# The last square of four norms is added on VectorE instead of being summed by TensorE as a tile of its own

## The chip, the cores and the metric

The kernel runs on one core of one Trainium2 chip. The metric is the device time of one execution in microseconds (us); lower is better. A core has TensorE (PE) for matrix products into PSUM, VectorE (DVE), ScalarE (ACT) and GpSimd (POOL) for elementwise work, and SyncE (SP), which here issues the loads of weights and the stores of the output.

## The reference

A decoder trunk of two layers on a 1024 x 1024 float32 activation `h` (1024 positions, 1024 features). Layer 0 mixes with a gated recurrence (RG-LRU) and latent attention, layer 1 with a chunkwise matrix memory (mLSTM); each mixer is followed by a convolutional gated MLP. What the change touches is the norm ahead of each of them:

```python
def rms_norm(x, g):
    xf = x.astype(jnp.float32)
    y = xf * lax.rsqrt(jnp.mean(xf * xf, axis=-1, keepdims=True) + EPS)
    return (y * g.astype(jnp.float32)).astype(x.dtype)

for layer in range(DEPTH):
    h = h + mixer(rms_norm(h, ...))                       # norms n0 (layer 0) and n1 (layer 1)
    h = h + conv_ffn(rms_norm(h, f_norm_g[layer]), ...)   # norms F0n and F1n
return rms_norm(h, final_norm_g)                          # norm nf
```

## The kernel before

`h` lies transposed in SBUF as `hT`: 8 tiles of 128 features (`KT` = 8, index k or m) by 1024 positions, and the positions are worked on in two halves of 512 (`HALF`, index s). Each product with float32 weights is made of three passes over rounded parts (`whi`, `wlo` for weights, `ahi`, `alo` for activations): lines 664 to 666 in general, 742 to 746 and 782 to 784 in the MLP. GpSimd makes the weight parts (L415 writes `whi`, L422 writes `wlo`) from tiles that SyncE loads, four slots ahead of TensorE; it may refill a slot once TensorE has read it. Each engine runs its own instructions in program order, and semaphores tie them together; there is no scheduler, so the order is the order of the code.

A wide norm (n0, F0n, n1, F1n, nf, in that order of the program) goes as follows for each half s.

1. ScalarE squares tile k of `hT` into one of two buffers (`act_square`, L564; the square of tile k goes to buffer k % 2, and it waits until the sum of square k - 2 has been taken).
2. VectorE adds the squares elementwise: `dve_accumulate` (L609) for k = 1 to 6 into `acc` (in F0n and F1n `accf`; in n1 the partial sums stand in PSUM). In nf GpSimd does it (`pool_accumulate`, L405).
3. TensorE sums over the 128 partitions: `pe_sums` (L539) takes the 128 x 128 blocks of the sum as weights against a column of ones, 4 matmuls of one column, and then 4 more for the square of tile 7, which has not been added.
4. ScalarE takes the root (`act_std`, L569), VectorE the reciprocal (L616), and then it builds a diagonal matrix (`dve_diagonal`, L617). TensorE multiplies it with ones to spread it over the partitions (`pe_spread`, L556).
5. VectorE scales `hT` by it (`dve_piece`, L629), ScalarE rounds (`act_round`, L593), VectorE writes the remainder (`dve_rest`, L637), and TensorE starts its products on these pieces.

Norm n0 is special: its products start on the unscaled activations (`raw_tiles` on TensorE, `raw_lo`, L2103, on VectorE), and their outputs are scaled afterwards with `rbc`, a copy of the spread factors. On VectorE the order after the last square of half 1 is: `angles()`, a chain of nine linked instructions for the rotary table (L2123 to L2131), then `dve_diagonal` for half 1, then the recurrence's convolution (`xrp`, L2149; `xc`, L2158 to L2163).

Of the kernel before, what the change touches and what calls it, by code (L numbers as in the profile page):

```python
# [27 lines left out]
KT = D // P  # L28
# [94 lines left out]
def build(nc, wt, xt, pos, par, con, wqb, wkvb, wlru, wg, spill, out):  # L123
    with ExitStack() as ctx:
# [5 lines left out]
        def sem(name):  # L130
            if name not in sems:
                sems[name] = ctx.enter_context(nc.semaphore(name))
            return sems[name]
# [240 lines left out]
        def units(name):  # L374

            tiles = small_norms.get(name, KT)
            if name in tile_by_tile:
                return [(k, s) for k in range(tiles) for s in range(2)]
            return [(k, s) for s in range(2) for k in range(tiles)]

        def nbase(name, kind):
            before = norms[:norms.index(name)]
            wide = [n for n in before if n not in small_norms]
            return {"sq": sum(len(units(n)) for n in before), "acc": 2 * (KT - 2) * len(wide),
                    "half": 2 * len(before), "piece": 2 * KT * len(wide)}[kind]

        in_hidden = ("F0n", "F1n")
# [1 line left out]
        def scratch(name):  # L389

            return (sqf, accf, diagf) if name in in_hidden else (sq, acc, diag)

        def sq_count(name, k, s):
            return nbase(name, "sq") + units(name).index((k, s)) + 1

        def acc_count(name, k, s):
            return nbase(name, "acc") + [u for u in units(name) if 1 <= u[0] <= KT - 2].index((k, s)) + 1

        def pool_accumulate(pool, name, k, s):

# [132 lines left out]
        def pe_sums(pe, name, s, squares):  # L533

            bank = norm_banks[name][s]

            def add(src, first, last):
                for c in range(4):
                    mm = nc.tensor.matmul(ps[:, bank, c:c + 1], src[:, (4 * s + c) * P:(4 * s + c + 1) * P], one_col,  # L539
                                          start=first and c == 0, stop=last, skip_group_check=True)  # L540
                return mm

            if name in small_norms:
                for k in range(small_norms[name]):
                    pe.wait_ge(sem("norm_sq"), sq_count(name, k, s))
                    mm = add(squares[:, k, :], k == 0, k == small_norms[name] - 1)
            else:
                pe.wait_ge(sem("norm_acc"), acc_count(name, KT - 2, s))
                add(scratch(name)[1], True, False)
                pe.wait_ge(sem("norm_sq"), sq_count(name, KT - 1, s))  # L550
                mm = add(squares[:, (KT - 1) % 2, :], False, True)
            mm.then_inc(sem("norm_mean"), 1)

        def pe_spread(pe, name, s, dg):
# [47 lines left out]
        def dve_accumulate(dve, name, k, s):  # L602

            dve.wait_ge(sem("norm_sq"), sq_count(name, k, s))
            if k >= 2:
                dve.wait_ge(sem("norm_acc"), acc_count(name, k - 1, s))
            squares, sums, _ = scratch(name)
            part = ps[:, 2 + s, :] if name == "n1" else sums[:, halves[s]]
            nc.vector.tensor_tensor(sums[:, halves[s]] if k == KT - 2 else part,  # L609
                                    squares[:, 0, halves[s]] if k == 1 else part,  # L610
                                    squares[:, k % 2, halves[s]], ALU.add).then_inc(sem("norm_acc"), 1)

# [454 lines left out]
        def dve_mlp(dve, ch, L, t0, layer, next_norm):  # L1067
# [195 lines left out]
            n = FG - 3  # L1263
# [24 lines left out]
            for n in range(4, 2 * KT):  # L1288
                m, s = n % KT, n // KT
                last_add(n)  # L1290
                if next_norm == "n1":
                    if n == 4:
                        dve_accumulate(dve, next_norm, 1, 0)
                        dve_accumulate(dve, next_norm, 2, 0)
                    if m >= 2:
                        dve_accumulate(dve, next_norm, m - 1, s)
                if n == KT + 4:
                    dve_diagonal(dve, ch, next_norm, 0, diag)
                if n == KT + 6:
                    if next_norm == "n1":  # L1300
                        dve_first_pieces(dve, next_norm, "o_g")
                    else:
                        for k in range(2):
                            final_piece(0, k)
# [7 lines left out]
        def dve_mixed_out(dve, ch, t0, x_count, next_norm, gain):  # L1312
            hb = half_base(t0)
            for m, s in out_order:
                dve.wait_ge(x_in[m], x_count)
                if s == 0:
                    dve.wait_ge(half_done, hb + m + 1)
                else:
                    if m == KT - 1:
                        dve_diagonal(dve, ch, next_norm, 0, scratch(next_norm)[2])  # L1320
                        dve_first_pieces(dve, next_norm, gain)
                    dve.wait_ge(w_used, t0 + m + 1)
                h = hT[:, m, halves[s]]
                nc.vector.tensor_tensor(h, h, ps[:, out_bank(m) + s, :], ALU.add).then_inc(sem("L1res"), 1)
                if (m, s) == (2, 1):
                    for half in range(2):
                        dve_accumulate(dve, next_norm, 1, half)
                elif m >= 3:
                    dve_accumulate(dve, next_norm, m - 1, s)

        def dve_out(dve, ch, L, t0, x_count, next_norm, gain):
            hb = half_base(t0)
            for m in range(KT):
                dve.wait_ge(x_in[m], x_count)
                for s in range(2):
                    if s == 0:
                        dve.wait_ge(half_done, hb + m + 1)
                    else:
                        if m == KT - 1:
                            dve_diagonal(dve, ch, next_norm, 0, scratch(next_norm)[2])  # L1340
                            dve_first_pieces(dve, next_norm, gain)
                        dve.wait_ge(w_used, t0 + m + 1)
                    h = hT[:, m, s * HALF:(s + 1) * HALF]
                    nc.vector.tensor_tensor(h, h, ps[:, 2 * (1 - m % 2) + s, :], ALU.add).then_inc(sem(L + "res"), 1)
                    if m >= 2:
                        dve_accumulate(dve, next_norm, m - 1, s)


        @block.tensor
# [720 lines left out]
        def _(dve):  # L2070
# [36 lines left out]
            for s in range(2):  # L2107
                for k in range(KT):
                    raw_lo(k, s)
                    if 2 <= k:  # L2110
                        dve_accumulate(dve, "n0", k - 1, s)
                    if s == 1 and k == 5:
                        dve.wait_ge(sem("const_in"), 16)
                        dve_diagonal(dve, ch, "n0", 0, diag)
# [475 lines left out]
```

## Time and profile before

| what | value |
|---|---|
| median of 3 runs | 2365.38 us (2363.57 to 2366.71) |
| the profiled execution's own time | 2363.12 us |
| its span, first to last instruction | 2361.3 us |
| what lies around the span | 1.8 us |
| mean granted TensorE clock, of full speed | 0.992 |
| TensorE busy (matmul) | 2288.9 us, 97% of the span |
| VectorE, ScalarE, GpSimd busy | 1337.3, 901.7 and 955.9 us |

Durations below come from the profiled execution. "Idle before" is time in which the engine had nothing to run, with the instruction whose end released it. Fp32 matmuls of one column appear twice each in the trace, so 4 of them are a row of x8.

### The profile page before, as it was taken

How to read it: one execution, taken by the hardware profiler on the slowest of the kernel's cores; microseconds unless marked ns; L12 is line 12 of the kernel's file. 1: busy time of each engine (PE TensorE's matmuls, PEld its weight loads, DVE VectorE, ACT ScalarE, POOL GpSimd, SP SyncE). 2: the span in 40 equal slices, each digit the busy share in tenths (PEclk: the TensorE clock that was granted, in tenths of full speed). 3: DMA queues.
4: the chain of work that ended last, by engine and by line, in shares of the span. 5: the costliest groups of instructions: out<-in, count | busy, mean ns of one | idle time of the engine just before them, and what ended most of it. 6: DMA issues, size and time to landing. Idle time of an engine off the chain costs nothing.

```text
span 2361.3 us, 31509 instructions
## 1 busy us (share of the span) xinstructions
PE 2288.9 (97%) x10291; PEld 1828.8 (77%) x10291; DVE 1337.3 (57%) x2179; ACT 901.7 (38%) x1599; POOL 955.9 (40%) x646
## 2 busy tenths in 40 slices
PE   6998999999999999999989999999999999999997
PEld 5785666778888888888868878878788888888885
DVE  7755555248755555555681115673885555555556
ACT  4534454214433333333441114451443333333333
POOL 3430000233455555555534332215335555555554
PEclk9999999999999999999999999999999999999998
DMA  4120000211011111111131110012111111111112
GB/s 166 45 63 10 0 0 1 90 45 45 27 48 51 54 53 53 53 53 54 54 125 57 51 44 27 23 48 101 37 36 54 54 53 47 52 50 48 53 54 89
DMA packets 34581, 122.05 MB, mean 52 GB/s; under 512 B 3840, under 2 KB 3968, under 8 KB 34240
## 3 DMA queue, kind: packets, MB, share of 16 engines
q1 hardware_dynamic: 31328, 105.39, 14.4%
q10 hardware_dynamic: 3168, 15.54, 1.7%
q8 instruction: 52, 0.85, 0.2%
q14 instruction: 33, 0.27, 0.0%
HBM read 112.52 MB, written 8.39 MB: 51 GB/s over the span
## 4 chain that ended last, share of the span: by engine, by line
PE 90%; DVE 6%; ACT 2%; issue 1%; POOL 0%; DMA 0%; ACTq 0%; DVEq 0%; POOLq 0%
PE ps L744 10%; PE ps L742 10%; PE ps L746 10%; PE ps L664 9%; PE ps L666 9%; PE ps L665 9%; PE ps L782 6%; PE ps L783 6%; PE ps L784 6%; PE ps L1491 3%; PE ps L1469 2%; PE ps L1451 1%; PE ps L1628 1%; PE ps L1632 1%; PE ps L1630 1%
## 5 line engine op out<-in xcount | busy, mean ns | idle before, releaser
L445 POOL TENSOR_TENSOR wlo<-stage,whi 128x512 fp32r<-128x512 f32 x308 | 397.3, 1295 | 460.4 <-ACT whi L907 456.5
L415 POOL TENSOR_TENSOR whi<-stage,cons 128x1024 fp32r<-128x1024 f32 x64 | 126.4, 1975 | 782.5 <-PE ps L666 588.0
L664 PE MATMUL ps<-ahi,whi 128*128 128x512 f32 x896 | 369.4, 412 | 29.8 <-POOL wlo L422 19.2
L666 PE MATMUL ps<-ahi,wlo 128*128 128x512 f32 x896 | 351.5, 392 | 0.0
L665 PE MATMUL ps<-alo,whi 128*128 128x512 f32 x896 | 351.1, 392 | 0.0
L1167 DVE TENSOR_TENSOR hT<-hT,ps 128x512 f32<-128x512 f32 x352 | 238.7, 685 | 160.5 <-PE ps L784 160.3
L907 ACT CAST whi<-stage 128x512 fp32r<-128x512 f32 x308 | 189.1, 620 | 363.5 <-POOL stage L458 181.2
L782 PE MATMUL ps<-hid_hi,whi 128*128 128x512 f32 x640 | 252.4, 394 | 1.5 <-DVE hT L1167 1.4
L784 PE MATMUL ps<-hid_hi,wlo 128*128 128x512 f32 x640 | 249.7, 390 | 0.0
L783 PE MATMUL ps<-hid_lo,whi 128*128 128x512 f32 x640 | 249.6, 390 | 0.0
L742 PE MATMUL ps<-ahi,whi 128*128 128x512 f32 x608 | 236.7, 389 | 0.0
L744 PE MATMUL ps<-alo,whi 128*128 128x512 f32 x608 | 236.7, 389 | 0.0
L746 PE MATMUL ps<-ahi,wlo 128*128 128x512 f32 x608 | 236.5, 389 | 0.0
L664 PEld LDWEIGHTS ps<-ahi,whi 128*128 128x128 f32 x896 | 169.8, 190 | 71.4 <-issue 31.7
L665 PEld LDWEIGHTS ps<-alo,whi 128*128 128x128 f32 x896 | 170.0, 190 | 36.6 <-issue 2.6
L666 PEld LDWEIGHTS ps<-ahi,wlo 128*128 128x128 f32 x896 | 169.4, 189 | 36.5
L422 POOL TENSOR_TENSOR wlo<-stage,whi 128x1024 fp32r<-128x1024 f32 x68 | 172.5, 2537 | 30.4 <-ACT whi L1770 25.3
L744 PE MATMUL ps<-rpiece,whi 128*128 128x512 f32 x456 | 179.8, 394 | 0.0
L742 PE MATMUL ps<-rpiece,whi 128*128 128x512 f32 x456 | 179.3, 393 | 0.0
L746 PE MATMUL ps<-rpiece,wlo 128*128 128x512 f32 x456 | 178.1, 391 | 0.0
L782 PEld LDWEIGHTS ps<-hid_hi,whi 128*128 128x128 f32 x640 | 120.5, 188 | 31.5 <-issue 6.1
L784 PEld LDWEIGHTS ps<-hid_hi,wlo 128*128 128x128 f32 x640 | 120.5, 188 | 25.4
(302 smaller groups left out, 3932.3 us busy)
## 6 DMA issues: line engine op xcount, KB each, us to landing
stage<-in_wt SPq DMA_DIRECT2D x184, 512.0 KB, 3.6
hT<-in_xt SPq DMA_DIRECT2D x16, 256.0 KB, 9.4
hT<-in_xt ACTq DMA_DIRECT2D x8, 512.0 KB, 7.5
spill<-hT ACTq DMA_DIRECT2D x1, 4096.0 KB, 12.7
hT<-spill ACTq DMA_DIRECT2D x8, 512.0 KB, 6.8
out<-hT SPq DMA_DIRECT2D x16, 256.0 KB, 2.1
wqb_s<-in_wqb ACTq DMA_DIRECT2D x1, 1024.0 KB, 4.7
wlru_s<-in_wlru ACTq DMA_DIRECT2D x1, 512.0 KB, 6.3
```

The source lines that it names most:

```text
L445: nc.gpsimd.tensor_tensor(block_lo(c), src, block_hi(c).bitcast(F32), ALU.subtract).then_inc(sem(L + "b_ready"), 1)
L664: nc.tensor.matmul(bank, hi, rhs_k[0][:, tok], start=k_first, stop=False)
L665: nc.tensor.matmul(bank, hi, rhs_k[1][:, tok], start=False, stop=False)
L666: return nc.tensor.matmul(bank, lo, rhs_k[0][:, tok], start=False, stop=k_last)
L742: nc.tensor.matmul(ps[:, bank, :], block_hi(c)[:, wk], hi, start=first and k == 0, stop=False, skip_group_check=True)
L744: nc.tensor.matmul(ps[:, bank, :], block_hi(c)[:, wk], lo, start=False, stop=False, skip_group_check=True)
L746: mm = nc.tensor.matmul(ps[:, bank, :], block_lo(c)[:, wk], hi, start=False, stop=(k == 3), skip_group_check=True)
L782: nc.tensor.matmul(bank, block_hi(b)[:, wk], hid_hi[:, j, tok], start=(j == 0), stop=False)
L783: nc.tensor.matmul(bank, block_hi(b)[:, wk], hid_lo[:, j, tok], start=False, stop=False)
L784: return nc.tensor.matmul(bank, block_lo(b)[:, wk], hid_hi[:, j, tok], start=False, stop=(j == 1))
L907: nc.scalar.copy(block_hi(c), src).then_inc(b_hi, 1)
L1167: nc.vector.tensor_tensor(h, h, ps[:, bank, :], ALU.add).then_inc(sem(L + "added"), 1)
```

## The change

In n0, F0n, n1 and F1n the square of tile 7 is now added to the others on VectorE: k runs from 1 to 7 there, and `pe_sums` multiplies only the sum, 4 matmuls per half in place of 8. Norm nf stays as it was. The counts of the semaphore `norm_acc` follow. `pe_sums` now waits for the added square instead of for the sum and the square apart.

```diff
-            return {"sq": sum(len(units(n)) for n in before), "acc": 2 * (KT - 2) * len(wide),
+            return {"sq": sum(len(units(n)) for n in before), "acc": 2 * (KT - 1) * len(wide),
...
+        def last_added_square(name):
+
+            return KT - 2 if name == "nf" else KT - 1
...
-                pe.wait_ge(sem("norm_acc"), acc_count(name, KT - 2, s))
-                add(scratch(name)[1], True, False)
-                pe.wait_ge(sem("norm_sq"), sq_count(name, KT - 1, s))
-                mm = add(squares[:, (KT - 1) % 2, :], False, True)
+                last = last_added_square(name)
+                pe.wait_ge(sem("norm_acc"), acc_count(name, last, s))
+                mm = add(scratch(name)[1], True, last == KT - 1)
+                if last < KT - 1:
+                    pe.wait_ge(sem("norm_sq"), sq_count(name, KT - 1, s))
+                    mm = add(squares[:, (KT - 1) % 2, :], False, True)
...
-            nc.vector.tensor_tensor(sums[:, halves[s]] if k == KT - 2 else part,
+            nc.vector.tensor_tensor(sums[:, halves[s]] if k == KT - 1 else part,
...
                     if m >= 2:
                         dve_accumulate(dve, next_norm, m - 1, s)
+                    elif m == 0 and s == 1:
+                        dve_accumulate(dve, next_norm, KT - 1, 0)
+                    if n == 2 * KT - 1:
+                        dve_accumulate(dve, next_norm, KT - 1, 1)
...
-                elif m >= 3:
+                elif 3 <= m < KT - 1:
                     dve_accumulate(dve, next_norm, m - 1, s)
+                elif m == KT - 1:
+                    if s == 0:
+                        for half in range(2):
+                            dve_accumulate(dve, next_norm, m - 1, half)
+                    dve_accumulate(dve, next_norm, m, s)
...
                     if 2 <= k:
                         dve_accumulate(dve, "n0", k - 1, s)
+                    if k == KT - 1:
+                        dve_accumulate(dve, "n0", k, s)
```

The same edit as in the second-to-last piece is made in `dve_out`, which serves F0n. The first piece with plus signs belongs to `dve_mlp`, which serves n1, the second to `dve_mixed_out`, which serves F1n.

How the instructions stand, first on VectorE at the end of norm n0, before. L2103 is the remainder of an unscaled piece, L609 an addition of squares, L2123 and on the rotary chain, L616 and L617 the diagonal of half 1.

```order
51 L609 TENSOR_TENSOR acc<-acc,sq 128x512
52 L2103 SCALAR_TENSOR_TENSOR alo<-hT,pars,ahi 128x512
53 L609 TENSOR_TENSOR acc<-acc,sq 128x512
54 L2123 CAST lat<-posi 64x1024
55 L2124 TENSOR_SCALAR lat<-lat,cons 64x1024
56 L2125 TENSOR_SCALAR lat<-lat,cons 64x1024
57 L2126 TENSOR_SCALAR lat<-lat 64x1024
58 L2128 SCALAR_TENSOR_TENSOR lat<-lat 64x1024 x3
59 L2130 TENSOR_SCALAR lat<-lat,cons 64x1024
60 L2131 TENSOR_SCALAR lat<-lat 64x1024
61 L616 RECIPROCAL small<-small 128x4
62 L617 TENSOR_TENSOR diag<-cons,small 128x512
```

The same place in the changed kernel (its lines are 6 to 22 higher):

```order
51 L615 TENSOR_TENSOR acc<-acc,sq 128x512
52 L2123 SCALAR_TENSOR_TENSOR alo<-hT,pars,ahi 128x512
53 L615 TENSOR_TENSOR acc<-acc,sq 128x512 x2
54 L2145 CAST lat<-posi 64x1024
55 L2146 TENSOR_SCALAR lat<-lat,cons 64x1024
56 L2147 TENSOR_SCALAR lat<-lat,cons 64x1024
```

One addition more stands ahead of the rotary chain, and so ahead of the diagonal of half 1.

On TensorE, at the sums of half 0 of norm n0, before:

```order
72 L666 MATMUL ps<-ahi,wlo 128x512
73 L539 MATMUL ps<-cons,acc 128x1 x4
74 L539 MATMUL ps<-cons,sq 128x1 x4
75 L664 MATMUL ps<-ahi,whi 128x512
```

and in the changed kernel:

```order
72 L672 MATMUL ps<-ahi,wlo 128x512
73 L543 MATMUL ps<-cons,acc 128x1 x4
74 L670 MATMUL ps<-ahi,whi 128x512
75 L671 MATMUL ps<-alo,whi 128x512
```

The four matmuls on the square are gone; this is so at eight places, two in each of the four norms.

On VectorE around the end of the output projection of layer 0 (norm F0n; F1n has the same form), before. L1344 adds a product to `hT`, L629 scales pieces, L637 writes remainders.

```order
366 L1344 TENSOR_TENSOR hT<-hT,ps 128x512
367 L609 TENSOR_TENSOR accf<-accf,sqf 128x512
368 L616 RECIPROCAL small<-small 128x4
369 L617 TENSOR_TENSOR diagf<-cons,small 128x512
370 L629 SCALAR_TENSOR_TENSOR piece_100<-hT,pars,ps 128x512
371 L629 SCALAR_TENSOR_TENSOR piece_104<-hT,pars,ps 128x512
372 L637 TENSOR_TENSOR alo<-piece_100,ahi 128x512
373 L1344 TENSOR_TENSOR hT<-hT,ps 128x512
374 L609 TENSOR_TENSOR accf<-accf,sqf 128x512
375 L629 SCALAR_TENSOR_TENSOR piece_108<-hT,pars,ps 128x512
376 L637 TENSOR_TENSOR alo<-piece_104,ahi 128x512
```

and in the changed kernel:

```order
366 L1359 TENSOR_TENSOR hT<-hT,ps 128x512
367 L615 TENSOR_TENSOR accf<-accf,sqf 128x512 x3
368 L622 RECIPROCAL small<-small 128x4
369 L623 TENSOR_TENSOR diagf<-cons,small 128x512
370 L635 SCALAR_TENSOR_TENSOR piece_100<-hT,pars,ps 128x512
371 L635 SCALAR_TENSOR_TENSOR piece_104<-hT,pars,ps 128x512
372 L643 TENSOR_TENSOR alo<-piece_100,ahi 128x512
373 L1359 TENSOR_TENSOR hT<-hT,ps 128x512
374 L615 TENSOR_TENSOR accf<-accf,sqf 128x512
375 L635 SCALAR_TENSOR_TENSOR piece_108<-hT,pars,ps 128x512
```

Ahead of the reciprocal three additions stand where one stood (square 6 of both halves, square 7 of half 0). Later the one addition that stands at row 374 is square 6 of half 1 before and square 7 of half 1 now.

## Rows read from the trace of the kernel before

**Rows 1.** The page: the chain of work that ended last, shares by engine

```profile
PE 90%; DVE 6%; ACT 2%; issue 1%; POOL 0%; DMA 0%; ACTq 0%; DVEq 0%; POOLq 0%
```

**Rows 2.** Timeline of TensorE in norm n0: start, duration, what, idle before

```profile
37.87 0.95 PE L539 MATMUL ps<-cons,acc 128*128 128x1 f32 x8
38.68 1.03 PE L539 MATMUL ps<-cons,sq 128*128 128x1 f32 x8
39.57 0.48 PE L664 MATMUL ps<-ahi,whi 128*128 128x512 f32 x1
...
57.91 1.13 PE L556 MATMUL ps<-diag,cons 128*128 128x512 f32 x2 [1.78 <-DVE diag L617]
```

**Rows 3.** Timeline of VectorE in norm n0, from the last addition on

```profile
42.86 0.69 DVE L609 TENSOR_TENSOR acc<-acc,sq 128x512 f32<-128x512 f32 x1
43.58 0.69 DVE L2123 CAST lat<-posi 64x1024 f32<-64x1024 int32 x1
...
46.61 3.74 DVE L2128 SCALAR_TENSOR_TENSOR lat<-lat 64x1024 f32<-64x1024 f32 x3
50.38 2.40 DVE L2130 TENSOR_SCALAR lat<-lat,cons 64x1024 f32<-64x1024 f32 x1
52.81 2.74 DVE L2131 TENSOR_SCALAR lat<-lat 64x1024 f32<-64x1024 f32 x1
55.79 2.06 DVE L617 TENSOR_TENSOR diag<-cons,small 128x512 f32<-128x512 f32 x1
```

**Rows 4.** Timeline of GpSimd at the same place

```profile
50.33 1.89 POOL L415 TENSOR_TENSOR whi<-stage,cons 128x1024 fp32r<-128x1024 f32 x1 [15.03 <-PE ps L666]
52.30 2.70 POOL L422 TENSOR_TENSOR wlo<-stage,whi 128x1024 fp32r<-128x1024 f32 x1
54.96 2.34 POOL L415 TENSOR_TENSOR whi<-stage,cons 128x1024 fp32r<-128x1024 f32 x1
57.38 2.70 POOL L422 TENSOR_TENSOR wlo<-stage,whi 128x1024 fp32r<-128x1024 f32 x1
61.86 2.51 POOL L415 TENSOR_TENSOR whi<-stage,cons 128x1024 fp32r<-128x1024 f32 x1 [1.78 <-PE ps L666]
64.44 3.25 POOL L422 TENSOR_TENSOR wlo<-stage,whi 128x1024 fp32r<-128x1024 f32 x1
```

**Rows 5.** Timeline of VectorE beside the last two rows above

```profile
61.33 4.12 DVE L2161 SCALAR_TENSOR_TENSOR xc<-xrp,pars,xc 128x1024 f32<-128x1024 f32 x2
```

**Rows 6.** TensorE's idle gaps (timeline), and windows: PE busy, granted clock, DMA

```profile
197.37 5.37 PE L1451 MATMUL ps<-lat,wh 128*128 128x512 f32 x8 [2.88 <-DVE kpe L2237]
2334.95 1.87 PE L539 MATMUL ps<-cons,acc 128*128 128x1 f32 x8 [2.70 <-POOL acc L405]
...
198.00:202.00 4.00, 4.00 (x7) 0.57 0.00 0
2335.00:2344.00 9.00, 9.00 (x31) 0.63 0.00 0
```

**Rows 7.** Timeline of norm F0n, three engines (F1n repeats it at 1653 to 1664)

```profile
517.23 0.68 DVE L609 TENSOR_TENSOR accf<-accf,sqf 128x512 f32<-128x512 f32 x1
517.97 1.05 PE L539 MATMUL ps<-cons,accf 128*128 128x1 f32 x8
526.46 0.63 ACT L564 ACTIVATE sqf<-hT 128x512 f32<-128x512 f32 x1 [0.70 <-DVE hT L1344]
526.94 0.74 DVE L629 SCALAR_TENSOR_TENSOR piece<-hT,pars,ps 128x512 f32<-128x512 f32 x1
528.34 0.50 PE L664 MATMUL ps<-ahi,whi 128*128 128x512 f32 x1 [0.74 <-DVE alo L637]
```

**Rows 8.** Timeline of norm n1, three engines

```profile
1195.50 1.87 DVE L1167 TENSOR_TENSOR hT<-hT,ps 128x512 f32<-128x512 f32 x3
1202.65 1.13 PE L556 MATMUL ps<-diag,cons 128*128 128x512 f32 x2 [0.83 <-DVE diag L617]
1208.66 0.47 PE L664 MATMUL ps<-ahi,whi 128*128 128x512 f32 x1 [2.12 <-DVE alo L637]
```

More of the change, by code:

```diff
@@ L396, in acc_count @@
         def acc_count(name, k, s):
-            return nbase(name, "acc") + [u for u in units(name) if 1 <= u[0] <= KT - 2].index((k, s)) + 1
+            return nbase(name, "acc") + [u for u in units(name) if 1 <= u[0] <= last_added_square(name)].index((k, s)) + 1
         def pool_accumulate(pool, name, k, s):
@@ L1344, in dve_out @@
                     nc.vector.tensor_tensor(h, h, ps[:, 2 * (1 - m % 2) + s, :], ALU.add).then_inc(sem(L + "res"), 1)
-                    if m >= 2:
+                    if 2 <= m < KT - 1:
                         dve_accumulate(dve, next_norm, m - 1, s)
+                    elif m == KT - 1:
+                        if s == 0:
+                            for half in range(2):
+                                dve_accumulate(dve, next_norm, m - 1, half)
+                        dve_accumulate(dve, next_norm, m, s)
         @block.tensor
```

## The prediction

> **What bounds the kernel now.** I read the page first, then the chain of waits, and then the timeline of each of the eight places where a sum is taken. The chain that ended last is 90% TensorE and 6% VectorE [rows 1]: TensorE is the bound, and almost always busy. So matmuls that go are worth their time only where TensorE doesn't wait for something else shortly after, and an addition on VectorE costs nothing only where nobody waits for it. The norms are the places where TensorE does wait. In n0 it stood idle for 1.78 us ahead of the second spread, until VectorE's diagonal was done [rows 2]; VectorE itself had run from its last addition through the rotary chain to that diagonal with no gap [rows 3]. In F0n TensorE waited 0.74 us for a piece [rows 7], in n1 0.83 and 2.12 us [rows 8]. F1n repeats F0n.
>
> **What the change removes.** A group of four matmuls is a row of x8. The groups start at 37.87 and 38.68 and the next product at 39.57 [rows 2]: a group takes 0.81 to 0.89 us, I take 0.85. Eight of them go: 6.8 us, if all of it reached the end.
>
> **What it adds and moves, norm by norm.** An addition lasts 0.68 us, and independent ones follow each other by 0.59 to 0.60: three of VectorE's in 1.87 us, the last 0.69 long, so (1.87 - 0.69) / 2 = 0.59 [rows 8]. One that waits for the result before it starts some 0.8 us after it: 0.69 for that one to end and 0.1 for the semaphore.
>
> *n0, half 0.* The sum's operand is ready long before 37.87, since TensorE arrives with no idle time. The addition falls into slack of VectorE, where ScalarE is late with its pieces. TensorE saves 0.81 us here, and everything it releases is earlier by that, GpSimd's work at 50.33 too, which waits for TensorE's last read of a slot [rows 4]: it becomes ready at 49.52.
>
> *n0, half 1.* This is where I expect the loss. The new addition starts 0.81 us behind that of 42.86 and depends on it, so the rotary chain starts at 44.39 in place of 43.58: +0.81. The three L2128 then start at 47.42, 48.67 and 49.93 instead of 46.61, 47.86 and 49.12 (1.25 us each, 3.74 for three) [rows 3]. Before, the third had started when GpSimd came at 50.33. Now GpSimd is ready at 49.52, inside the second, and the rows show what follows. At 61.86 GpSimd came while the first of two operations on 1024 columns was running (from 61.33; the pair took 4.12 us, to 65.45): GpSimd's took 2.51 instead of 1.89, so it waited some 0.6 for the first to end, and then the second ended only at 65.45, 1.08 behind GpSimd's end at 64.37 [rows 4, 5]. The two engines exclude each other, and the one that is waiting goes first. The same in the chain: L2130, L2131 and the diagonal took 2.40, 2.74 and 2.06 us, against some 0.7 for such sizes alone (43.58, 0.69), and ended at 52.78, 55.55 and 57.85, 0.55 to 0.56 behind GpSimd's ends at 52.22, 55.00 and 57.30 [rows 3, 4]. So VectorE advances by one operation per operation of GpSimd, and what counts is how many of them it meets. It was three; it becomes four.
>
> Worked through with the intervals of these rows: GpSimd's first runs from 49.90, when the second L2128 ends, to 51.75; the third L2128 ends at 51.75 + 1.08 = 52.83. GpSimd's second ends at 51.75 + 3.32 = 55.07 (as 67.69 - 64.37, a case with such an operation in between), L2130 at 55.63. GpSimd's third ends 2.30 later (57.30 - 55.00), at 57.37, L2131 at 57.92; its fourth 2.78 later (60.08 - 57.30), at 60.15, and the diagonal, late by one step, at 60.70. Before it was 57.85: **+2.85 us**. The two savings of TensorE are lost there, since it only waits longer: 1.78 + 2 x 0.85 + 2.85 = 6.3 us. If the exclusion did not bite, the diagonal would be late by 0.81 alone; that is the lower bound, 2.85 the upper one but for one more step of GpSimd, 2.3 to 2.8 us. Nothing later takes the delay back: TensorE, ScalarE's copy of the factors and the convolution all hang on this spread.
>
> The Trainium skill ("SBUF — State Buffer", section "SBUF: two separate sides") has the port pair that VectorE and GpSimd share as an exclusive lock for the whole instruction, taken by whoever starts first, the loser going on 115 ns after the end. By that the diagonal would end 0.115 + 0.69 = 0.80 behind GpSimd, not 0.55 as the rows have it, and the sum would be 0.25 us higher. I keep the rows' number.
>
> *The clock after the gap.* The granted clock fell to the lower of its two levels, 1.2 GHz, behind idle gaps of 2.88 and 2.70 us: its means were 0.57 over 4 us and 0.63 over 9 us [rows 6], a loss of (1 - 0.57) x 4 = 1.7 and (1 - 0.63) x 9 = 3.3 us. Behind gaps of 1.78 and 2.12 us [rows 2, 8] the matmuls went on at the full rate. The gap of 6.3 us should make it fall. I take the middle, **+2.4 us**, bounds 0 and 3.3.
>
> *F0n and F1n.* Half 0: the operand was ready at 517.91 and TensorE began at 517.97 [rows 7]. Now square 6 of half 1 and square 7 of half 0 follow on VectorE at 517.83 and 518.43, so TensorE begins at 519.17: 1.20 later, less 0.89 saved, +0.3. Half 1 has no more additions than before, but the one there now waits for ScalarE's square, which ends at 527.09: it starts at 527.16, not 526.34 (0.60 ahead of the piece), and the piece of 526.94 starts 0.82 later. TensorE, which waits for that piece's remainder at 528.34, gives up 0.82 and saves 0.81 behind it: 0. Each norm **+0.3 us**, bounds 0 and 1.1, if VectorE should not catch up.
>
> *n1.* The addition of square 7 of half 0 comes between the residual additions of 1195.50, which shifts the ones behind it by 0.6, then ScalarE's squares, its table load and root, the diagonal, and the spread that already waits 0.83 us at 1202.65 [rows 8]. So the saving in half 0 is idle time again, and the spread comes 0.6 later. Half 1 repeats F0n: one more addition that waits for its square costs the piece 0.8, and TensorE saves 0.8. **+0.65 us**, bounds 0 and 1.5.
>
> **The sum.** 2.85 + 2.4 + 0.3 + 0.65 + 0.3 = **+6.5 us**. On the profiled execution's own 2363.12 us (span 2361.3 and 1.8 around it) that is 2369.6; the median of the runs is 2.3 us above that execution, so I predict **2371.9 us**, 0.27% more. A measurement of this kernel tells about 0.2%, 4.7 us, from no change.
>
> **The rivals.**
>
> *The savings arrive.* If no addition were waited for, 6.8 us less: 2358.6. For it: TensorE is the bound [rows 1]. Against: in n0 and n1 it waits for VectorE's diagonal already [rows 2, 8], in F0n and F1n it took up the sum 0.06 us after its operand was there [rows 7]. It decides only if the new addition takes less than the saving in all eight places. 5%.
>
> *The costs meet the savings.* n0's extra addition is hidden, or the diagonal late by no more than the 0.85 us per half that TensorE saves elsewhere, and no clock falls: 0 + 0.3 + 0.65 + 0.3 = +1.3 us at 0 for n0, with 0.81 for n0 +2.1: 2366.7 to 2367.5. For it: the order in which the two engines take turns at 49.5 rests on 0.4 us between 49.52 and 49.93. Against: the four cases in the rows all go the same way. 15%.
>
> *The collision, but no fall of the clock*: +4.1, 2369.5. For it: TensorE's clock did not fall behind 1.78 and 2.12 us; against: 6.3 us is more than twice the gaps behind which it did. 13%.
>
> *More falls of the clock.* In n1 the gap of 2.12 us stays [rows 8], and behind it comes one like that of 0.74 in F0n [rows 7], which grows to 1.55. A fall there costs 1.7 to 3.3 us more, or GpSimd catches VectorE a further time in n0, 2.3 to 2.8 us: 2374 to 2377. 14%.
>
> *My forecast*, the collision in n0 and a fall of the clock behind it, 2370 to 2374: 50%. The last 3% are for what I have not seen.
>
> **How the numbers follow.** The range reaches from 2366.5, just below the case where costs and savings meet, to 2376.0, which takes in most of a second fall; outside lie the savings' case and the upper end. Faster by over 0.2%: the savings' case and a little of the unseen, 0.06. Within 0.2%, below 2370.1: the meeting case, the one without a fall, and the lower edge of my own, 0.30. Slower: 0.64.
>
> **What the changed profile would show.** Each L543 group x8 alone, none on the square in n0, F0n, n1, F1n. In n0 two additions at 42.9 and 43.7; the third L2150 (the former L2128) lasting some 2.9 us; the diagonal ending at 60.7 and TensorE idle 6.3 us ahead of the second spread; a granted clock near half from 61 to 66. In F0n TensorE waiting 1.2 us for its sum; in n1 the spread 0.6 us later relative to the sums. I would be wrong if the third L2150 takes 1.25 us (no collision), if the clock stays up behind the gap, or if TensorE's gap in n0 is under 4 us.

## The result and the profile after

The changed kernel takes 2371.8 us (median of 6 runs, 2370.42 to 2375.9), the kernel before 2364.61 us (6 runs beside it, 2363.57 to 2367.38). The ratio is 1.0033 with a 95% interval of 1.0023 to 1.0043: slower by 7.2 us, where 6.5 was forecast. (A ratio here is taken over the runs and not from the two medians, so it can differ a little from their quotient.) The profiled execution took 2374.04 us (span 2372.3), 10.9 more than the profiled one of before, so it lies above the median, and its rows show one loss more than the typical run may have.

The page of the changed kernel: its busy line and the chain by engine.

```profile
PE 2288.9 (96%) x10227; PEld 1827.0 (77%) x10227; DVE 1343.4 (57%) x2187; ACT 901.9 (38%) x1599; POOL 956.7 (40%) x646
...
PE 87%; DVE 7%; ACT 2%; issue 2%; POOL 1%; DMA 0%; POOLq 0%; ACTq 0%; DVEq 0%; SPq 0%
```

TensorE has 64 records fewer, which are 32 matmuls, and yet its busy time is 2288.9 us, as it was before: what the eight groups gave is taken back by slower matmuls, and the whole loss of 11.0 us in the span is idle time, 83.4 us of the span in place of 72.4. In the chain TensorE's share went from 90% [rows 1] to 87%, VectorE's from 6 to 7.

Who TensorE waited for, in the changed kernel (total, times, longest):

```profile
PE ps L670 <- DVE alo L643: 9.3, 7, 2.1
PE ps L562 <- DVE diag L623: 8.2, 3, 6.1
...
PE ps L543 <- DVE accf L615: 2.6, 2, 1.3
```

The waits for a diagonal were 4.0 us in all, the longest 1.78 [rows 2], and are 8.2 now. The one for `accf` is new: 1.3 us in F0n and as much in F1n.

The timeline of n0 in the changed kernel, VectorE, GpSimd and TensorE (start, duration, what, idle before); they answer to [rows 2 to 4]:

```profile
42.98 1.48 DVE L615 TENSOR_TENSOR acc<-acc,sq 128x512 f32<-128x512 f32 x2
44.49 0.69 DVE L2145 CAST lat<-posi 64x1024 f32<-64x1024 int32 x1
...
47.52 5.32 DVE L2150 SCALAR_TENSOR_TENSOR lat<-lat 64x1024 f32<-64x1024 f32 x3
52.87 2.76 DVE L2152 TENSOR_SCALAR lat<-lat,cons 64x1024 f32<-64x1024 f32 x1
55.67 2.27 DVE L2153 TENSOR_SCALAR lat<-lat 64x1024 f32<-64x1024 f32 x1
...
58.18 2.50 DVE L623 TENSOR_TENSOR diag<-cons,small 128x512 f32<-128x512 f32 x1
...
49.71 2.04 POOL L419 TENSOR_TENSOR whi<-stage,cons 128x1024 fp32r<-128x1024 f32 x1 [14.24 <-PE ps L672]
51.83 3.25 POOL L426 TENSOR_TENSOR wlo<-stage,whi 128x1024 fp32r<-128x1024 f32 x1
55.04 2.34 POOL L419 TENSOR_TENSOR whi<-stage,cons 128x1024 fp32r<-128x1024 f32 x1
57.46 2.67 POOL L426 TENSOR_TENSOR wlo<-stage,whi 128x1024 fp32r<-128x1024 f32 x1
...
60.74 1.22 PE L562 MATMUL ps<-diag,cons 128*128 128x512 f32 x1 [6.13 <-DVE diag L623]
```

The rotary chain starts at 44.49 in place of 43.58. GpSimd comes inside the second of the three L2150, the three take 5.32 us instead of 3.74, and each of the next three operations of VectorE ends 0.55 or 0.56 us behind one of GpSimd's. The diagonal is done at 60.68; it was done at 57.85. TensorE waits 6.13 us for it instead of 1.78.

Windows over n0 and over n1 of the changed kernel (from:to, its length; busy time of TensorE, its weight loads, VectorE, ScalarE, GpSimd; granted clock, DMA share, GB/s):

```profile
58.00:61.00 3.00, 0.26 (x1) 0.26 (x2) 2.97 (x3) 0.00 (x0) 2.13 (x1) 0.58 0.05 19
61.00:64.00 3.00, 3.00 (x6) 1.68 (x7) 0.75 (x2) 1.15 (x3) 0.00 (x0) 0.50 0.55 175
64.00:66.00 2.00, 2.00 (x8) 1.57 (x7) 1.93 (x3) 1.32 (x2) 0.00 (x0) 0.67 0.01 4
...
1205.00:1208.00 3.00, 3.00 (x10) 2.44 (x11) 1.13 (x3) 2.15 (x3) 0.00 (x0) 0.56 0.00 0
...
1220.00:1223.00 3.00, 1.86 (x4) 1.49 (x5) 2.93 (x5) 1.24 (x2) 0.00 (x0) 0.50 0.87 371
1223.00:1226.00 3.00, 3.00 (x13) 2.70 (x12) 1.71 (x4) 0.40 (x2) 0.00 (x0) 0.50 1.17 502
```

Behind the wait in n0 the granted clock is at the lower level, 1.2 GHz (a mean of 0.50 from 61 to 64). The mean of 0.58 from 58 to 61, which is half speed for 2.5 of these 3 us, puts the fall at 58.5, while TensorE still stood idle (until 60.74), so some 2.2 us of the low stretch cost nothing. From 61 to 66 the loss is (1 - 0.50) x 3 + (1 - 0.67) x 2 = 2.2 us. Laid beside the trace of before, instruction by instruction, everything behind n0 comes 5.0 us later; 5.25 was forecast. By 500 us the distance is 6.95, though no changed norm lies between: low stretches of the clock differ from one execution to the next there too (one of 6.8 us at 181 to 188 here, one of 3.4 at 177.6 to 181.0 in the trace of before).

TensorE's waits in F0n and n1 of the changed kernel (timeline):

```profile
526.12 1.05 PE L543 MATMUL ps<-cons,accf 128*128 128x1 f32 x8 [1.30 <-DVE accf L615]
...
1204.26 1.05 PE L543 MATMUL ps<-cons,acc 128*128 128x1 f32 x8 [1.09 <-DVE acc L615]
...
1211.94 1.13 PE L562 MATMUL ps<-diag,cons 128*128 128x512 f32 x2 [0.82 <-DVE diag L623]
...
1217.97 0.47 PE L670 MATMUL ps<-ahi,whi 128*128 128x512 f32 x1 [2.13 <-DVE alo L643]
...
1221.13 0.79 PE L670 MATMUL ps<-ahi,whi 128*128 128x512 f32 x1 [1.15 <-DVE alo L643]
```

In F0n the wait is 1.30 (1.20 forecast), and the norm nets about 0.2 us; F1n nets 0.25. In n1 the distance to before grows from 7.3 us to 13.0. A new wait of 1.09 us stands ahead of the first sum, and the clock is low at 1205 and again for some 10 us from 1219 (the windows above); it stayed at 1.00 in n1 before. After n1 the trace of before loses what this one does not, which brings 13.0 back to 10.9: 1.65 us of that at 1410, where the clock fell before (granted mean 0.60 from 1409 to 1413) and does not here, and the rest in the last norm, where the low stretches differ too.

### The profile page after: what moved, and what is told of

The parts are those of the page before. It is cut to its first block, busy times and chain, and to the rows that moved or that the text cites. A ratio compares the mean times of both kernels' runs of the same rounds, so it can differ in the third digit from the quotient of the medians.

```text
span 2372.3 us, 31397 instructions
## 1 busy us (share of the span) xinstructions
PE 2288.9 (96%) x10227; PEld 1827.0 (77%) x10227; DVE 1343.4 (57%) x2187; ACT 901.9 (38%) x1599; POOL 956.7 (40%) x646
## 4 chain that ended last, share of the span: by engine, by line
PE 87%; DVE 7%; ACT 2%; issue 2%; POOL 1%; DMA 0%; POOLq 0%; ACTq 0%; DVEq 0%; SPq 0%
PE ps L750 10%; PE ps L748 10%; PE ps L752 10%; PE ps L670 8%; PE ps L672 8%; PE ps L671 8%; PE ps L788 6%; PE ps L790 6%; PE ps L789 6%; PE ps L1511 3%; PE ps L1489 2%; PE ps L1471 1%; PE ps L1648 1%; PE ps L1650 1%; PE ps L1652 1%
```

## The experiments

In all of them the code names the norm and the half in a set, so that each half's last square is added on VectorE or summed on TensorE as before. Line numbers are up to 12 higher than in the changed kernel (in most, L568 is the spread, L549 the sum, L2156 or L2157 the three long instructions, L425 and L432 GpSimd's). Offsets are of one instruction against the same one in the trace of before. The kernel before was run beside each group: 2363.52 us for the first four, 2363.68 for the next four, 2364.29 for the last four.

| kernel | median us (runs) | ratio to before, 95% interval |
|---|---|---|
| e1_only_n0 | 2368.76 (9) | 1.0024 [1.0014, 1.0034] |
| e2_all_but_n0 | 2366.27 (11) | 1.0012 [1.0003, 1.0021] |
| e3_n0_half0 | 2367.21 (10) | 1.0015 [1.0006, 1.0024] |
| e4_n0_half1 | 2366.54 (10) | 1.0011 [1.0002, 1.0020] |
| e5_change_split | 2366.29 (11) | 1.0003 [0.9994, 1.0012] |
| e6_before_split | 2363.21 (11) | 0.9994 [0.9985, 1.0003] |
| e7_n0_split | 2362.8 (11) | 0.9994 [0.9985, 1.0003] |
| e8_n0_filled | 2365.74 (11) | 1.0008 [0.9999, 1.0017] |
| e9_only_n1 | 2363.43 (12) | 0.9999 [0.9990, 1.0007] |
| e10_F0n_F1n | 2365.01 (12) | 1.0003 [0.9995, 1.0012] |
| e11_n0_held | 2365.41 (12) | 1.0002 [0.9994, 1.0011] |
| e12_n0_split_held | 2363.36 (11) | 0.9994 [0.9985, 1.0003] |

### Which norm costs: e1, e2, e9, e10

```diff
+        added_last = {("n0", 0), ("n0", 1)}
...
-                    if k == KT - 1:
+                    if k == KT - 1 and ("n0", s) in added_last:
                         dve_accumulate(dve, "n0", k, s)
```

> Only norm n0 adds its last squares on VectorE; F0n, n1 and F1n are as before. Theory (one more turn between VectorE and GpSimd, then a fall of the clock): the diagonal of half 1 ends near 60.7 us, TensorE is idle about 6.1 us ahead of the second spread, and this norm alone costs some +5 us, so about 2369.6 against 2364.6. Rival (VectorE is only late by its own 0.8 us, the loss sits in the other norms): the diagonal ends near 58.7 and the time is within 2 us of before.

> F0n, n1 and F1n add their last squares on VectorE; n0 is as before. Theory: +0.3, +0.6 and +0.3 us in the timeline, +1.3 us in all where the clock stays up, up to 5 us more in executions in which it falls in n1, as in the profiled execution of the changed kernel (clock 0.50 from 1218 to 1229 us). Rival (the loss of n1 is a fixed part of the change): +6 us in every run.

> Only n1's two last squares are added. It parts the 2.75 us that e2_all_but_n0 cost (the three norms n1, F0n, F1n). The prediction's term for n1 is 0.65 us and for the other two 0.3 each. Theory 1 (the term was too small because the granted clock falls in n1 in part of the executions): 1.5 to 3 us slower than before, with a wider spread of times. Theory 2 (the terms were right): 0.65 us slower. Rival: n1 is neutral and F0n and F1n carry the cost: within 0.5 us.

> Only the last squares of F0n and F1n are added. Theory by the prediction's terms: 0.6 us slower than before. If the 2.75 us of e2_all_but_n0 sit here and not in n1, 2 us slower or more; the trace of e2_all_but_n0 showed 0.75 us at F0n and next to nothing left behind F1n, which would make 0.8.

e1 came at +5.2 us, and its trace repeats the changed kernel's: the three L2156 take 5.47 us, the diagonal ends at 60.77, TensorE waits 5.99 us, and the offset behind n0 is 5.34. e2 came at +2.7, above the 1.3 of the terms and well below the rival's 6. Its one trace doesn't show where the rest sits, as it is of the fastest of its 11 runs (2362.2). e10 gave +0.7 (terms: 0.6). e9 gave -0.9 by the medians and no difference by the ratio, whose interval reaches from 2.4 us faster to 1.7 slower; that excludes neither 0.65 nor theory 1's low end, but it excludes the 5.7 us that n1 cost in the profile after as the rule for a kernel with n1 alone. Its runs lie in two groups, 2361.82 to 2365.7 (nine) and 2368.0 to 2369.4 (three). n0 and the rest add up: 5.2 + 2.7 = 7.9 for 7.2 measured, so 5.2 of the loss is n0's. e9 and e10 together (-0.2 us by the medians, 0.5 by the ratios) do not add up to the 2.7 of e2; with intervals of some 2 us to either side of each they don't contradict it either, so where e2's excess over the terms comes from stays open.

e9 was profiled with the clock low in n1. TensorE's timeline, and a window (columns as above):

```profile
1212.14 0.47 PE L676 MATMUL ps<-ahi,whi 128*128 128x512 f32 x1 [2.12 <-DVE alo L649]
...
1215.30 0.50 PE L676 MATMUL ps<-ahi,whi 128*128 128x512 f32 x1 [1.54 <-DVE alo L649]
```

```profile
1200.00:1205.00 5.00, 5.00 (x17) 3.88 (x15) 2.70 (x5) 3.00 (x5) 0.00 (x0) 0.66 0.00 0
```

Over n1 its offset grows by 2.1 us, of which (1 - 0.66) x 5 = 1.7 is the low stretch and 0.4 the rest. In the trace of e2 the clock stayed at 1.00 there and the offset grew by 0.55 to 0.75, depending on where the norm is taken to end; the prediction's term is 0.65. The two waits of 2.12 and 1.54 are there either way: the second was 0.74 before, so it grew by 0.80, as forecast. What differs from execution to execution is the clock. A fall in n1 doesn't need the change either. In e6, whose n1 is that of the kernel before, the windows read (columns as above, the granted clock third from the end):

```profile
1208.00:1212.00 4.00, 2.97 (x8) 1.94 (x9) 3.94 (x7) 2.03 (x4) 0.00 (x0) 0.70 0.62 258
1212.00:1216.00 4.00, 4.00 (x25) 3.58 (x24) 3.00 (x6) 1.11 (x3) 0.00 (x0) 0.87 0.91 393
```

e4 and e7 have such a fall in an unchanged n1 too. Of the ten traces with an unchanged n1 three show one, which costs 0.6 to 1.0 us there; of the four with a changed n1 (the changed kernel, e2, e5, e9) three do, and the norm costs 2.0, 2.1 and 5.7 us. So few traces don't show that the change makes a fall in n1 more frequent. It is the same in F0n: the clock was low from 517.6 to 521.0 in e2 and for as long in e10 (1.7 us each), but also in e1, e6, e7 and e11, whose F0n is unchanged.

### Which half of n0: e3 and e4

```diff
+        added_last = {("n0", 0)}     # e3; e4: {("n0", 1)}
```

> Only half 0 of norm n0 adds its last square on VectorE; half 1 and the other norms are as before. TensorE and GpSimd are 0.8 us earlier, VectorE's rotary chain is where it was. Theory (what counts is how many of GpSimd's instructions VectorE meets): the third L2128 has started at 49.1, before GpSimd is ready at 49.5, so GpSimd waits for it, the diagonal ends where it did (57.9, within 0.3) and the time is that of before, unless the longer gap of 2.6 us in TensorE brings the clock down (+1.7). Rival (an earlier GpSimd costs VectorE by itself): the diagonal ends 2 us or more later.

> Only half 1 of norm n0 adds its last square on VectorE; half 0 and the other norms are as before. VectorE's rotary chain is 0.8 us later, GpSimd comes at 50.3 as before. Theory: the third L2128 starts at 49.9, still ahead of GpSimd, which waits for it; the diagonal is 0.8 us late and ends near 58.7, TensorE's gap is 3.5 us and the clock may fall behind it: +0.8 us without and some +2.5 with the fall. Rival (the added addition alone makes the collision, whatever GpSimd does): the diagonal ends near 60.7 and the cost is +5 us, as with both halves.

Timeline of e3 (VectorE, GpSimd, TensorE):

```profile
46.43 5.41 DVE L2156 SCALAR_TENSOR_TENSOR lat<-lat 64x1024 f32<-64x1024 f32 x3
...
48.87 1.90 POOL L425 TENSOR_TENSOR whi<-stage,cons 128x1024 fp32r<-128x1024 f32 x1 [13.70 <-PE ps L678]
...
59.74 1.22 PE L568 MATMUL ps<-diag,cons 128*128 128x512 f32 x1 [5.08 <-DVE diag L629]
```

Timeline of e4:

```profile
47.73 3.74 DVE L2156 SCALAR_TENSOR_TENSOR lat<-lat 64x1024 f32<-64x1024 f32 x3
...
50.66 2.56 POOL L425 TENSOR_TENSOR whi<-stage,cons 128x1024 fp32r<-128x1024 f32 x1 [15.44 <-PE ps L678]
...
58.93 1.22 PE L568 MATMUL ps<-diag,cons 128*128 128x512 f32 x1 [3.37 <-DVE diag L629]
```

e4 went as expected: the chain is later by one addition, GpSimd waits for the third instruction (2.56 instead of 1.89), the diagonal ends 1.0 us later, and the kernel is 3.0 us slower, where 2.5 was expected with a fall of the clock (its granted mean is 0.65 from 58 to 61). e3 went against me: 3.7 us slower, where nothing, or 1.7 with a fall, was expected. I had held that it takes both halves, the chain later and GpSimd earlier, to bring the collision about. With half 0 alone the chain is not delayed at all, and still the three take 5.41 us. By the prediction's intervals GpSimd would be ready at 50.33 - 0.81 = 49.52, 0.4 us behind the third one's start at 49.12; it came at 48.87, some 0.6 more, because TensorE was 0.6 us earlier in that execution from 24 us on. So GpSimd's shift can do it alone, once the margin of 1.2 us in the kernel before is down to 0.4, and a few tenths of a us between executions then decide. VectorE's shift alone leaves as much (in e4 the third started at 50.25 and GpSimd came at 50.66), and there the collision didn't occur in the one trace. e3's runs spread over 5.8 us (2363.96 to 2369.71), which would fit both outcomes occurring, but only one run has a trace, and that is the slowest of the ten (2369.71).

### Is it the collision, and is it the clock: e11 and e8

```diff
# e11: e1, and ahead of GpSimd's loop over the weight tiles
+            pool.wait_ge(sem("dve_chain"), 31)
             with pool.Fori(1, T_FFN0 // RING) as i:
                 first_tiles(i)
```

> As e1_only_n0 (n0's two last squares added), but GpSimd's first cast of the next weight tile is held until VectorE's third long rotary instruction has ended, about 51.2 us, which is 0.9 us later than in the kernel before. It takes away the earlier start of GpSimd and leaves the rest of the change. Theory (all of n0's loss comes from GpSimd's starting inside the second of these three instructions): the three take 3.74 us again, the next two 2.3 and 2.8, the diagonal ends at 58.6 to 58.9 instead of 60.8, TensorE waits about 4 us instead of 6.0, and the kernel is 2 us (up to 3.7, if less clock is lost) faster than e1_only_n0, so 2365.5 to 2366.5. Rival (GpSimd's turn is only put off, the contention is the same sum wherever it falls): the diagonal ends near 60.8 and no gain on e1_only_n0.

Timeline of e11 (VectorE, GpSimd, TensorE):

```profile
47.41 3.74 DVE L2157 SCALAR_TENSOR_TENSOR lat<-lat 64x1024 f32<-64x1024 f32 x3
51.18 0.75 DVE L2159 TENSOR_SCALAR lat<-lat,cons 64x1024 f32<-64x1024 f32 x1
51.97 2.27 DVE L2160 TENSOR_SCALAR lat<-lat 64x1024 f32<-64x1024 f32 x1
...
51.51 2.17 POOL L425 TENSOR_TENSOR whi<-stage,cons 128x1024 fp32r<-128x1024 f32 x1 [16.16 <-DVE lat L2157]
...
57.04 2.07 PE L569 MATMUL ps<-diag,cons 128*128 128x512 f32 x2 [3.40 <-DVE diag L630]
```

With GpSimd held until the third instruction is over, VectorE meets two of its operations ahead of the diagonal's end instead of four: the next instruction too is free of it (0.75 us). The diagonal ends at 56.98, 3.8 us sooner than in e1 and 1.6 sooner than I had expected, since I had counted one meeting too many. e11 is 1.1 us above before by the medians (2365.41, 2365.5 to 2366.5 expected), 1.0002 by the ratio, against 1.0024 for e1. Nothing but GpSimd's start differs between the two: the collision is the cause of n0's loss.

```diff
# e8: e1, and 26 matmuls, whose output is overwritten later, ahead of n0's second spread
+                        pe.wait_ge(sem("rbc_in"), 1)
+                        for _ in range(26):
+                            nc.tensor.matmul(ps[:, 6, :], whi[:, 2, 0:P], ahi[:, 0, halves[0]], start=True, stop=True)
                         pe_spread(pe, "n0", 1, diag)
```

> Only n0's two last squares are added, as in e1_only_n0, and 26 matmuls whose output is overwritten later stand ahead of n0's second spread, where TensorE waited 6.0 us for VectorE's diagonal. It separates the two terms of n0. Theory (VectorE is late by the collision with GpSimd, 2.85 us, and the granted clock that falls behind the idle stretch costs the rest of the 5.3 us): the diagonal still ends near 60.8, the granted clock behind the gap stays near 1.0, the offset behind n0 is 2.9 to 3.2 us and the median is about 2.2 us below that of e1_only_n0 (near 2366.5 against 2363.5 of before). Rival (the clock does not depend on what TensorE did in the gap): low clock as before and e8 equal to e1_only_n0, 2368.8. Second rival: the fillers run over the diagonal's end and cost up to 1 us themselves.

Timeline and window of e8:

```profile
53.73 6.06 PE L1404 MATMUL ps<-ahi,whi 128*128 128x512 f32 x26
60.49 0.70 PE L568 MATMUL ps<-diag,cons 128*128 128x512 f32 x1 [0.71 <-DVE diag L629]
```

```profile
61.00:64.00 3.00, 3.00 (x14) 2.28 (x13) 1.63 (x4) 2.33 (x4) 0.00 (x0) 1.00 0.60 178
```

The spread is as late as in e1 (60.49), but TensorE was busy until 0.7 us ahead of it, and the clock stays at 1.00 where e1 has 0.50. The offset behind n0 is 2.6 us against 5.34, and the median lies 2.1 us above its own before, where e1's lies 5.2 above. So of n0's 5.3 us about 2.6 are VectorE's delay and 2.7 the clock behind the idle stretch; the terms were 2.85 and 2.4. The division is good to some 0.2 us, as VectorE was that much earlier in e8 than in e1 before anything differed (the addition of square 6 starts at 42.67 and 42.91).

### Taking VectorE's rotary work off the path: e6, e7, e5, e12

```diff
# e6 (kernel before), e7 (e1), e5 (whole change), e12 (e11): the chain's last two
# instructions move out of angles(), behind the diagonal of half 1
+            def angles_end():
+                c2 = cons[rows, C_ROPE + 2:C_ROPE + 3]
+                ch.link(nc.vector.tensor_scalar(ang, ang, c2, SIN_MAX, ALU.add, ALU.min))
+                nc.vector.tensor_scalar(ang, ang, -SIN_MAX, None, ALU.max).then_inc(sem("angles"), 1)
...
             gate_in(0)
+            angles_end()
```

> The kernel before with that one move: the rotary chain's last two instructions behind the diagonal. It tells what the place of the diagonal is worth without the change. Theory: before, the diagonal came at 55.79 and TensorE waited 1.78 us for it, while with the move the diagonal can start by 51.5 to 52.9, at the end of the sum, so the wait goes and the kernel is 1.5 to 1.8 us faster (near 2361.9). The change would then be worth only 0.5 us in n0 (e7 against e6), two sums of 0.95 us less a clash of VectorE and GpSimd. Rival: the wait only moves to the next thing, same as before within 0.5 us.

> Only n0's two last squares are added, as in e1_only_n0, and the rotary chain's last two instructions on VectorE (2.77 and 2.27 us beside GpSimd) come behind the diagonal of half 1 instead of ahead of it. Theory (these two stand in the way of the diagonal, and the collision sets when each ends): the third of the three long rotary instructions still ends near 53.0, the diagonal ends near 55.6 instead of 60.8, TensorE waits about 1 us for it instead of 6.0, the clock does not fall, and the kernel is about 2.3 us faster than before (near 2361.3). Rival (the two instructions are only put where something else waits for VectorE, the rest of half 1 or the first elements of the projection behind the norm): gain of e7 against before within 0.5 us. If the collision with GpSimd now takes in the diagonal as well, it ends 0.5 to 1 us later, near 56.5.

> The whole change with that move of the rotary chain's last two instructions. Theory: n0 gives 2.3 us, the other norms cost together 1.25 us by the prediction's terms (2.75 us by the run of e2_all_but_n0), so 1.0 us faster to 0.5 us slower than before, 2362.5 to 2364, and 7 to 8 us faster than the changed kernel. Rival (in n1 the clock falls as in the changed kernel's profile whatever n0 does, 5 us): 2.5 to 3 us slower than before, near 2366.5.

> e11_n0_held with the rotary chain's last two instructions behind the diagonal of half 1 as well. Theory: the third long rotary instruction ends at 51.2, the diagonal starts when its reciprocal is there (near 52.5, the sum's end at 51.4 and ScalarE's root behind it) and ends by 54.0, so that TensorE waits at most 0.5 us where e7_n0_split waited 1.88, and n0 gives both saved sums and the old wait back: 3.3 to 3.7 us, near 2360.2 for the whole kernel against 2363.7 of before. Rival (GpSimd's held tile then comes too late for TensorE's weights, or VectorE's second half of the next block is late): gain within 1.5 us of before.

Timeline and window of e7:

```profile
55.39 1.12 PE L568 MATMUL ps<-diag,cons 128*128 128x512 f32 x2 [1.88 <-DVE diag L629]
```

```profile
58.00:61.00 3.00, 3.00 (x11) 2.36 (x10) 2.96 (x2) 1.05 (x1) 1.61 (x2) 0.67 0.26 22
```

Timeline and windows of e12:

```profile
54.78 1.02 PE L569 MATMUL ps<-diag,cons 128*128 128x512 f32 x2
...
90.29 0.77 PE L677 MATMUL ps<-ahi,whi 128*128 128x512 f32 x1 [2.54 <-DVE lg L2217]
```

```profile
90.00:92.00 2.00, 1.71 (x4) 1.45 (x5) 1.34 (x3) 1.80 (x2) 1.11 (x1) 0.50 0.00 0
...
176.00:182.00 6.00, 6.00 (x19) 5.13 (x20) 0.96 (x3) 1.45 (x7) 0.00 (x0) 0.50 0.00 0
```

The move does what it was meant to do in n0. In e6 TensorE no longer waits for the diagonal, in e7 it waits 1.88 us and not 5.99, in e12 not at all: the spread comes at 54.78 instead of 57.91, and since that execution was 0.6 us late at 24 us, n0 gave 3.7 us, the whole of what was expected. But the times followed only in part: 0.5, 0.9 and 0.9 us below before, each 0.9994 with an interval that takes in 1, where 1.8, 2.3 and 3.5 had been expected: in size, e6 and e12 came as their rivals had it, and e7 nearer to its rival than to the theory. In e7 the clock was low right behind the wait of 1.88 (0.67 from 58 to 61). In e12 the next wait, for `lg`, was 2.54 us long, where it is 1.85 in the kernels before and changed, and the clock was low behind it (0.50); from 176 to 182 us it was low throughout, where before has a mean of 0.72, and behind that, with those 0.6 us taken into account, the kernel was 0.4 us later than before. The gain was there and was given back within 130 us, by a longer wait and by slower clock. Whether all executions lose it in these places isn't known; each kernel has one trace.

e5, the whole change with the move, fell into two groups of runs: four from 2360.63 to 2362.97, seven from 2365.44 to 2367.26; its profile (2365.44) is of the second and shows a low clock at 1200.5 in n1 and at six other places ahead of the last norm. Its median is 2.6 us above before, as the rival had it (2.5 to 3) and not the theory; its ratio is 1.0003. The move takes back most of the change's loss (7.2 us, ratio 1.0033), but makes no kernel that is measurably faster than before.

## Why the prediction held, point by point

**n0, half 0** (the saving is idle time, GpSimd comes earlier): as forecast. GpSimd ran from 49.71 (ready at 49.52 by the forecast), and in e3, with this half alone, VectorE's chain starts no later than before (43.40).

**n0, half 1** (one more turn of GpSimd, +2.85): right in place and size. The chain started at 44.49 (44.39 forecast), the second and third instructions with GpSimd between, the diagonal ended at 60.68 (60.70). The rows of after agree with those of before: GpSimd's last operation ends at 57.46 + 2.67 = 60.13, and the diagonal 0.55 behind it. The Trainium skill ("SBUF — State Buffer", section "SBUF: two separate sides") has the shared port pair as an exclusive lock for a whole instruction and gives "blocked until DVE-end + ~115 ns" for a GpSimd held up by VectorE. Carried over to a VectorE held up by GpSimd, as in the prediction, that figure makes an estimate 0.25 us later than the rows, and the measured 0.55 decides. Not every operation of VectorE takes a turn: the reciprocal on 4 columns (57.97, 0.18 us) ran beside GpSimd at its usual length, and so did `xrp`, which reads PSUM, in the kernel before (57.77, 0.68 us). That the collision was forecast for the right reason shows in e11, where it is taken away, and e8, where only its delay is left. One part of the reasoning was wrong: I saw the collision as a matter of two shifts adding up, and e3 shows that GpSimd's shift alone can do it.

**The clock behind the gap** (+2.4, bounds 0 to 3.3): 2.2 by the windows, 2.7 by e8 against e1. The long gaps did bring it down: it was low in or behind each of those of 3.37 to 6.13 us in n0 (the changed kernel, e1, e3, e4, e11), and not in e8, where TensorE was kept busy. The step's premise, that gaps of 1.78 and 2.12 us leave the clock alone and those of 2.7 to 6.3 do not, did not hold: it was low behind 1.88 us in e7, behind 2.14 in the unchanged n1 of e6, and behind a wait of 1.85 in e11 that left it at 1.00 in before. The trace of before had already shown more falls than the two that the prediction read: one behind a wait of 1.49 us at 1407.73 (granted mean 0.60 from 1409 to 1413), and one with no wait at all, behind 32 records of one-column matmuls (timeline, then windows of the kernel before):

```profile
173.63 3.63 PE L539 MATMUL ps<-cons,sqb 128*128 128x1 f32 x32
...
176.00:178.00 2.00, 2.00 (x15) 1.86 (x15) 1.07 (x3) 0.71 (x4) 0.00 (x0) 0.90 0.00 0
178.00:180.00 2.00, 2.00 (x6) 1.51 (x6) 0.49 (x1) 0.74 (x4) 0.00 (x0) 0.50 0.00 0
```

So the term has the right size and cause, but the size, the middle of wide bounds, is in part luck.

**F0n and F1n** (+0.3 each): the sum's wait came at 1.30 (1.20 forecast), the piece's at 1.53 against 0.74; F0n nets 0.2 and F1n 0.25, and e10 measures 0.7 for both, with an interval from 1.2 us faster to 2.8 slower.

**n1** (+0.65): the sum of the step was right, 0.55 to 0.75 in e2, and the wait for the second piece grew as forecast (0.74 to 1.54). The place of the half 0 delay was not: I had it at the spread, whose wait stayed at 0.82 in the changed kernel (1.11 in e2), while a wait of 1.09 us that I had not forecast came ahead of the first sum. In the profiled execution the norm cost 5.7 us because the clock fell there twice. That is the rival with more falls of the clock, which I had given 14% and priced at 1.7 to 3.3 us for one fall; two falls cost 5.0. (By these prices its time would be 2373.6 to 2375.2; the 2377 of the prediction doesn't follow from them.) It is why the profiled execution took 2374.04 and not 2369.6. The runs of after lie between 2370.42 and 2375.9, and of the median's 7.2 us only 6.5 are in the terms, so falls in n1 are likely in some of its executions. How many I can't say, nor that the change brings them about, since they occur in an unchanged n1 too and e9 showed no cost. That the median came within 0.7 us of the forecast is luck to that extent.

**The savings arrive**, the rival on the other side, fell. Each removed group did give TensorE 0.9 us on the spot (in n0 the offset goes from +0.26 to -0.62 at the first sum and to -1.51 at the second), but the next wait for VectorE took it back, or it repaid a wait that the addition had made longer.

## What to carry to other kernels

Before work moves to an engine with spare time, look at what the receiving engine does next and for whom: VectorE was 57% busy, but at this place ran without a gap to a diagonal that TensorE waited for. A saving on the bound engine also makes its partners start earlier; where two of them exclude each other, a few tenths of a us decide how many operations collide, so work out the margins on both sides. And a short wait of TensorE may be paid twice, in itself and in the clock behind it: keep it busy or the wait away, and check in the full time that a local gain survives.

## What the runs showed of the hardware that I had not expected

- The same wait left TensorE's clock up or not. Ahead of the product at 92.29 us of before and at 92.82 of e11 stands a wait of 1.85 us for `lg`; the granted clock from 94 to 96 us is 1.00 in the first and 0.53 in the second. A fall can't be foretold from the length of the gap just ahead, and the one at 177.6 us of before came with no gap, behind one-column matmuls.
- A gain of 3.7 us in n0 (e12) had become a loss of 0.4 by 182 us: half a us went at 72.5, 0.7 through a longer wait for `lg`, and the rest through two stretches of low clock where before had one. The time of this kernel moves less than its local waits do.
- Holding GpSimd back by some 1.5 us (e11 against e1: 51.51 for 49.95) made the diagonal ready 3.8 us sooner: two operations of VectorE ran in 1.25 and 0.75 us (the third of the long ones and the one behind it) that took 3.0 and 2.77 us beside GpSimd.
